# Cross-attention of a decoder step: each head's memory values are multiplied by its output weights once, instead of per token

**Trace summary.** One profiled execution on the slowest core, in us unless ns is written; L12 is line 12 of the kernel. 1 busy time (PEld: TensorE's weight loads), 2 busy tenths in 40 slices (PEclk: granted clock), 3 DMA queues, 4 the chain that ended last, 5 costly groups with the idle time before them and its releaser, 6 DMA issues.

```text
span 2268.5 us, 33173 instructions; the slowest of 8 cores (2253.2 to 2268.5 us)
## 1 busy us (share of the span) xinstructions
PE 2168.2 (96%) x13013; PEld 1109.8 (49%) x13264; DVE 877.5 (39%) x1323; ACT 473.2 (21%) x947; POOL 115.6 (5%) x219
## 2 busy tenths in 40 slices
PE   5999999999999999989998999999999999999998
PEld 2445555555554455544444544454444544445443
DVE  3434677752221142425374122404224042240417
ACT  2333456740000043321343000000000000000013
POOL 0000000000000000111110000000000000000000
PEclk8999999999999999999999999999999999999999
DMA  9433257878669837998982344333443334435324
GB/s 236 141 89 63 38 102 176 181 158 195 104 104 162 174 73 121 150 158 138 173 153 47 66 75 75 60 63 65 75 75 61 62 64 75 75 63 100 62 56 167
DMA packets 47398, 242.46 MB, mean 107 GB/s; under 512 B 5648, under 2 KB 8208, under 8 KB 25616
## 3 DMA queue, kind: packets, MB, share of 16 engines
q0 software_dynamic: 30960, 178.30, 47.3%
q1 hardware_dynamic: 16288, 62.03, 8.3%
HBM read 398.01 MB, written 20.59 MB: 185 GB/s over the span
## 4 chain that ended last, share of the span: by engine, by line
PE 88%; DMA 6%; DVE 2%; issue 2%; ACT 1%; DVEq 0%; SPq 0%; POOL 0%; another core or an unknown queue 0%; ACTq 0%; POOLq 0%
PE PS L342 43%; PE PS L1064 12%; PE PS L834 5%; PE PS L401 5%; PE PS L389 5%; PE PS L752 4%; PE PS L813 3%; PE PS L1037 2%; DMA RA<-cv 2%; PE PS L352 2%; DMA RX<-xs 2%; PE PS L374 1%; PE PS L682 1%; DMA RX<-xprev 1%; PE PS L668 1%
## 5 line engine op out<-in xcount | busy, mean ns | idle before, releaser
L342 PE MATMUL PS<-RH,SL 128*128 128x512 bf16 (+2 forms) x5504 | 920.0, 325 | 9.1 <-DVE RX L1605 2.0
L342 PEld LDWEIGHTS PS<-RH,SL 128*128 128x128 bf16 x5616 | 474.3, 98 | 451.5 <-issue 3.8
L1857 DVE TENSOR_TENSOR RA<-RA,PS 128x512 bf16<-128x512 f32 x132 | 65.3, 549 | 626.0 <-PE PS L342 624.2
L1064 PE MATMUL PS<-SL,RA 128*128 128x512 bf16 x1270 | 280.9, 379 | 2.2 <-DVE RA L1857 0.3
L1910 DVE TENSOR_TENSOR RX<-RX,PS 128x512 f32<-128x512 f32 x360 | 245.9, 687 | 72.5 <-PE PS L1064 52.2
L1424 ACT ACTIVATE RA<-PS 128x512 f32<-128x512 f32 x132 | 55.4, 492 | 908.0 <-PE PS L342 901.3
L1064 PEld LDWEIGHTS PS<-SL,RA 128*128 128x128 bf16 x1296 | 125.7, 98 | 154.7 <-issue 4.9
L389 PE MATMUL PS<-RH,SL 128*128 128x512 bf16 (+2 forms) x790 | 136.3, 324 | 3.0 <-DVE RA L1646 0.8
L752 PE MATMUL PS<-SL,RA 128*128 128x512 bf16 x564 | 126.2, 383 | 5.2 <-DVE RX L1744 4.4
L834 PE MATMUL PS<-SL,RA 128*128 128x512 bf16 x555 | 129.0, 385 | 1.6 <-issue 0.6
L1806 DVE TENSOR_TENSOR RX<-RX,PS 128x512 f32<-128x512 f32 x144 | 96.4, 686 | 51.8 <-PE PS L834 50.9
(11 more groups left out here) (196 smaller groups left out, 1560.9 us busy)
## 6 DMA issues: line engine op xcount, KB each, us to landing
SL<-w_in POOLq DMA_DIRECT2D x24, 1024.0 KB, 12.4
SL<-w_gate POOLq DMA_DIRECT2D x22, 1024.0 KB, 8.3
SL<-w_up POOLq DMA_DIRECT2D x22, 1024.0 KB, 8.0
SL<-w_down POOLq DMA_DIRECT2D x20, 1024.0 KB, 8.2
RA<-ck POOLq DMA_DIRECT2D x32, 512.0 KB, 10.5
RA<-cv POOLq DMA_DIRECT2D x32, 512.0 KB, 13.0
RX<-xp SPq DMA_DIRECT2D x13, 1024.0 KB, 7.6
RX<-xprev SPq DMA_DIRECT2D x8, 1024.0 KB, 18.0
```

The lines of the kernel that those rows point to most:

```text
L342: ins = pe.matmul(psf(k, b0 + i, n), w[:, kc, 128 * c:128 * c + 128], src[:, kc, t0:t0 + n], start=kc == 0, stop=kc == KC - 1)
L1064: ins = pe.matmul(psf(k, down_bank(n)), k.hid[:, g % 2, k_, 128 * t:128 * t + 128], w[:, k_, co:co + 512], start=k_ == 0, stop=k_ == 3)
L1857: dve.tensor_tensor(out=k.hid[:, g % 2, i % 4, t0:t0 + n], in0=k.gsb[:, t0:t0 + n], in1=psf(k, bank, n), op=ALU.mult).then_inc(*S["v_hid"] ...
```

**Starting point.**

| what | us |
|---|---|
| median of 3 runs (lowest to highest) | 2379.63 (2275.93 to 2609.79) |
| profiled execution | 2270.25 |
| its span on the slowest core | 2268.5 |
| PE busy | 2168.2 (96%) |
| DVE busy | 877.5 (39%) |
| ACT busy | 473.2 (21%) |
| DMA, mean over the span | 107 GB/s |

**Reference program.**

```python
def memory_kv(mem, ln_mem_g, w_mk, w_mv):
    hm = rmsnorm(mem, ln_mem_g)
    mk = (hm @ w_mk).reshape(B, N, XA_HEADS, XA_DIM)      # 4 heads of 512
    mv = (hm @ w_mv).reshape(B, N, XA_HEADS, XA_DIM)      # N = 256
    return mk, mv                                         # both are outputs too

def memory_xattn_sublayer(x, ln_g, w_xq, w_xo, mk, mv):
    h = rmsnorm(x, ln_g)
    q = (h @ w_xq).reshape(B, T, XA_HEADS, XA_DIM)
    s = jnp.einsum('bthd,bnhd->bhtn', q, mk) * (XA_DIM ** -0.5)
    p = jax.nn.softmax(s, axis=-1)
    o = jnp.einsum('bhtn,bnhd->bthd', p, mv).reshape(B, T, D_MODEL)
    return x + o @ w_xo

yp = memory_xattn_sublayer(yp, ..., mk_p, mv_p)                  # prompt tokens
ys = memory_xattn_sublayer(ys, ..., cache_mem_k, cache_mem_v)    # sample tokens
yp = ffn_sublayer(yp, ...); ys = ffn_sublayer(ys, ...)
```

**Modification.** For each head h, the 256 x 512 values times the 512 x 2048 rows of the output weights make a 256 x 2048 matrix; the softmax weights of the prompt tokens are then multiplied by it. Values are now stored transposed (their output layout and the host's packing of `w_mv` follow). The last pass takes heads 2 and 3 in one accumulation. Query steps of heads 2 and 3 are split in two, with a value tile behind each half. Cache blocks are taken two at a time, over four column groups of TensorE. There are 38 steps instead of 56. Two blocks of the first feed-forward projections and the last sample output move into the last two steps. The order of the weight blocks and the size of a cache block are unchanged. The diff, cut to its core:

```diff
-PHASES = (("xq", 1), ("xo", 0), ("xq", 2), ("xo", 1), ("xq", 3), ("xo", 2), ("xo", 3))
-NSTEP = 8 * len(PHASES)
-ATTN_AT = (0, 2, 4, 6, 9, 13, 17, 21, 25, 29, 33, 37, 40, 42, 44, 46)
-CACHE_AT = ((), (0,), (1,), (2, 3), (4,), (5,), (6, 7))
+STEPS = ([(("xq", 1, u), (), ((0, u),)) for u in range(8)]
+         + [(("xq", 2, u), ((0, 2 * u), (0, 2 * u + 1)) if u < 4 else (), ((1, 2 * u - 8), (1, 2 * u - 7)) if u >= 4 else ()) for u in range(8)]
+         + [(("xq", 3, u), ((1, 2 * u), (1, 2 * u + 1)) if u < 4 else (), ()) for u in range(8)]
+         + [(None, (), ((2, 2 * u), (2, 2 * u + 1))) for u in range(4)]
+         + [(None, (), tuple((3, 4 * u + i) for i in range(4))) for u in range(2)]
+         + [(None, ((3, u),), ()) for u in range(8)])
+NSTEP = len(STEPS)
+PAIR = NSTEP - 8
+ATTN_AT = tuple(range(0, 24, 2)) + (24, 25, 26, 27)
+M_FROM = (0, 4, 8, 12, 16, 20, 24, 30, 35, NSTEP)
+CSTEP = [(m, s - M_FROM[m]) for m in range(9) for s in range(M_FROM[m], M_FROM[m + 1])]
+SAMPLE_AT = {9: 0, 17: 1, 28: 2, 37: 3}
+def pairs_at(m, off):
+    if m == 8:
+        return ()
+    return {1: (0,), 2: (1,), 3: (2, 3)}.get(off, ()) if M_FROM[m + 1] - M_FROM[m] == 4 else (off - 1,) if 1 <= off <= 4 else ()
...
 def pe_mem_values(k, pe, cb):
-    for t in range(2):
...
-            ins = pe.matmul(psf(k, 4 + t), k.hmT[:, kc, 128 * t:128 * t + 128], k.vslot[s0 + kc // 8][:, kc % 8, :], start=kc == 0, stop=kc == KC - 1)
+    for m in range(4):
...
+            ins = pe.matmul(psf(k, 4 + c, 256), w[:, kc, 128 * c:128 * c + 128], k.hmT[:, kc, :], start=kc == 0, stop=kc == KC - 1)
...
+def pe_mem_out(k, pe, h, w, held):
+    nt, cb = divmod(w, 4)
+    b = 4 + w % 2
+    for j in k.wxo[h]:
+        pe.wait_ge(*W.landed(j))
+    sig, event = held[b]
+    pe.wait_ge(*S[sig].at(*event))
+    held[b] = ("a_b", (h, w))
+    wo = W.tile(k.wxo[h][cb // 2])
+    for kc in range(4):
+        ins = pe.matmul(psf(k, b), k.mvT[:, 4 * h + kc, 128 * nt:128 * nt + 128], wo[:, kc, 512 * (cb % 2):512 * (cb % 2) + 512], start=kc == 0, stop=kc == 3)
+    ins.then_inc(*S["p_b"].tick(h, w))
+def pe_pv_tile(k, pe, h, u, held):
+    heads = (h,) if h < 3 else (2, 3)
+    pe.wait_ge(*S["a_pT"].at(4 * h + u // 2))
+    pe.wait_ge(*S["a_b"].at(h, 7))
     for cb in range(4):
         b = xo_bank(h, u, cb)
         sig, event = held[b]
         pe.wait_ge(*S[sig].at(*event))
         held[b] = ("v_xo", (h, u, cb))
+        for hd in heads:
+            for nt in range(2):
+                ins = pe.matmul(psf(k, b), k.qo[hd % 2][:, 2 + nt, 128 * u:128 * u + 128], mem_out(k, hd)[:, nt, 512 * cb:512 * cb + 512],
+                                start=hd == heads[0] and nt == 0, stop=hd == heads[-1] and nt == 1)
+        ins.then_inc(*S["p_xo"].tick(h, u, cb))
...
 def pe_attn_scores(k, pe, i):
     if i > 0:
-        pe.wait_ge(*S["a_ex"].at(i - 1))
+        pe.wait_ge(*S["a_pT"].at(i - 1))
...
-def pe_attn_values(k, pe, i, e2):
...
-            ins = pe.matmul(psf(k, 5, 256, 256 * k_), k.mvb[:, nt, e0:e0 + 128], k.pT[:, i % 2, nt, :], start=nt == 0, stop=nt == 1)
...
+def pe_cache_keys(k, pe, hd, p):
+    for b in range(2):
+        pe.wait_ge(*S["d_c%d" % ((n + b) % 4)].at(n + b))
...
     for dc in range(4):
-        for i in range(2):
+        for g in range(4):
+            ins = pe.matmul(k.PS[32 * g:32 * g + 32, 6 + p // 2, 256 * (p % 2):256 * (p % 2) + 256], k.qo[hd % 2][:, dc, TP + 32 * g:TP + 32 * g + 32],
+                            kt[g // 2][:, g % 2, dc, :], start=dc == 0, stop=dc == 3)
+    ins.then_inc(*S["p_ss"].tick(hd, p))
...
+def pe_cache_values(k, pe, hd, p):
...
     for nt in range(2):
-        for i in range(2):
+        for g in range(4):
+            ins = pe.matmul(k.PS[32 * g:32 * g + 32, 7, :], k.psT[:, p, nt, 32 * g:32 * g + 32], vt[g // 2][:, g % 2, nt, :], start=p == 0 and nt == 0, stop=p == 3 and nt == 1)
...
 def pe_xa(k, pe):
+        if xq is not None and pvs:
+            for i in range(2):
+                pe_xq_half(k, pe, xq[1], xq[2], i, held)
+                pe_pv_tile(k, pe, *pvs[i], held)
         else:
+            if xq is not None:
+                pe_xq_half(k, pe, xq[1], xq[2], None, held)
+            for h, u in pvs:
+                pe_pv_tile(k, pe, h, u, held)
+        for h, w in outs:
+            pe_mem_out(k, pe, h, w, held)
+        for p in pairs_at(m, off):
+            (pe_cache_keys if m % 2 == 0 else pe_cache_values)(k, pe, m // 2, p)
+        if step in SAMPLE_AT:
+            pe_xo_sample(k, pe, SAMPLE_AT[step], held)
+        if step in FIRST_AT:
...
+            pe.wait_ge(*S["v_nev"].at(29))
+            pe_proj_tb(k, pe, j, 0, k.hT, TB[0], b).then_inc(*S["p_first"].tick(name, 0, 0))
+        if step >= PAIR + LAG:
...
+            pe_norm(k, pe, 26 + step - PAIR - LAG)
...
 def pe_ffn_first(k, pe, jg, ju, held):
-    pe_proj_tb(k, pe, jg, 0, k.hT, TB[0], FFN_FIRST[0][0]).then_inc(*S["p_first"].tick("gate", 0, 0))
-    pe_cache_turn(k, pe, 7)
     pe_norm(k, pe, 32)
     pe_norm(k, pe, 33)
-    pe_xo_tile(k, pe, 3, 8, held)
-    pe_proj_tb(k, pe, ju, 0, k.hT, TB[0], FFN_FIRST[1][0]).then_inc(*S["p_first"].tick("up", 0, 0))
...
 def act_attn_turn(k, act, i):
-    act.activation(out=k.pT[:, i % 2].rearrange("p c l -> p (c l)"), in_=psb(k, 4)[:, 0:512], func=AF.Copy).then_inc(*S["a_pT"].tick(i))
...
+    act.activation(out=k.qo[hd % 2][:, 2:4, 256 * r:256 * r + 256], in_=psb(k, 3)[:, 0:512].rearrange("p (c l) -> p c l", c=2),
+                   func=AF.Copy).then_inc(*S["a_pT"].tick(i))
+def act_mem_out(k, act, h, w):
+    act.wait_ge(*S["p_b"].at(h, w))
+    act.activation(out=mem_out(k, h)[:, nt, 512 * cb:512 * cb + 512], in_=psf(k, 4 + w % 2), func=AF.Copy).then_inc(*S["a_b"].tick(h, w))
...
     for step in range(NSTEP):
-        m, off = divmod(step, 7)
-        for b in CACHE_AT[off]:
+        for _ in range(2 * len(pairs_at(*CSTEP[step]))):
             if n < 64:
                 cache(n)
             n += 1
```

More of the change, by code:

```diff
@@ L251, in declare @@
     k.osb = sfb[:, 1024:1536]
+    k.pn = [oof.bitcast(BF16)[:, 4096:4608].rearrange("p (t n) -> p t n", t=2), sfb[:, 1536:2048].rearrange("p (t n) -> p t n", t=2)]
+    k.osT = k.RA[:, 8 * T + 8192:8 * T + 8704].rearrange("p (c l) -> p c l", c=4)
+    k.xn3 = [q[:, 0:2, 0:1024] for q in k.qo]
     k.hid = k.RA[:, 0:8 * T].rearrange("p (a k t) -> p a k t", a=2, k=4)
@@ L264, in order_cache @@
     k.freed = {k.wxq[0]: -2, k.wxq[1]: -1}
-    for p, (what, hd) in enumerate(PHASES):
-        for i in range(2):
-            k.freed[(k.wxq[2 * hd:] if what == "xq" else k.wxo[hd])[i]] = 8 * p + (4 * i + 3 if what == "xq" else 7)
+    for step, (xq, _, _) in enumerate(STEPS):
+        if xq is not None:
+            k.freed[k.wxq[2 * xq[1] + xq[2] // 4]] = step
+        if step in SAMPLE_AT:
+            for j in k.wxo[SAMPLE_AT[step]]:
+                k.freed[j] = step
     for j in range(k.wxo[3][1] + 1, len(k.W.blocks)):
@@ L271, in order_cache @@
         hd, i = divmod(n, 16)
-        k.used["cache", n] = ("p_ss", (hd, i)) if i < 8 else ("p_sv", (hd, i - 8))
+        k.used["cache", n] = ("p_ss", (hd, i // 2)) if i < 8 else ("p_sv", (hd, (i - 8) // 2))
 def order_weights(k):
@@ L299, in order_weights @@
     xq_blocks(0)
[L300 to L304, removed]
+    for h in range(4):
+        if h < 3:
+            xq_blocks(h + 1)
+        k.wxo.append([w.down(k.w_xo, h, i) for i in range(2)])
     k.wgate, k.wup, k.wdown = [], [], []
@@ L366, in pe_norm @@
     S = k.S
-    pe.wait_ge(*(S["a_xn"] if n % 2 == 0 and n > 16 else S["v_xn"]).at(n))
+    pe.wait_ge(*(S["a_xn"] if n % 2 == 0 and n > 16 or n >= 26 else S["v_xn"]).at(n))
     if n > 26:
@@ L791, with pe_xq_half @@
 XQ_FIRST = ((1, 3, 4), (2, 0, 5))
-FFN_FIRST = ((7, 0, 2), (6, 1, 3))
+FFN_FIRST = ((2, 0, 6), (3, 1, 7))
+FIRST_AT = (PAIR + 6, PAIR + 7)
 def xo_bank(h, u, cb):
-    return (4 * u + cb) % (4 if h == 3 else 3)
-def pe_xq_half(k, pe, hd, u, held):
+    if h == 3:
+        return (4 * u + cb) % 2
+    return (4, 5, 1 if u < 8 and u // 2 % 2 == 0 else 0)[(4 * u + cb) % 3]
+def pe_xq_half(k, pe, hd, u, part, held):
     S, W = k.S, k.W
@@ L804, in pe_xq_half, with mem_out @@
     w = W.tile(j)
-    pe.wait_ge(*W.landed(j))
     tbs = ((0, TB[0]),) if half == 0 else ((1, TB[1]), (2, TB[2]))
[L807 to L811, removed]
+    if part != 1:
+        pe.wait_ge(*W.landed(j))
+        for bank, _ in tbs:
+            sig, event = held[bank]
+            pe.wait_ge(*S[sig].at(*event))
+            held[bank] = ("a_qx", (hd, c, half))
+    for kc in range(KC) if part is None else range(8 * part, 8 * part + 8):
         for bank, (t0, n) in tbs:
             ins = pe.matmul(psf(k, bank, n), w[:, kc, 128 * (c % 2):128 * (c % 2) + 128], k.hT[:, kc, t0:t0 + n], start=kc == 0, stop=kc == KC - 1)
-    ins.then_inc(*S["p_q"].tick(hd, c, half))
-    k.used[j] = ("p_q", (hd, c, half))
-def pe_xo_tile(k, pe, h, u, held):
+    if part != 0:
+        ins.then_inc(*S["p_q"].tick(hd, c, half))
```

(143 more changed lines are left out.)

127 lines of the change are left out of this document (56 added, 71 removed).

**Predicted.** TensorE bounds attention before; afterwards loads (280 us at full share) exceed its 277 us. Of some 53 us saved on TensorE about half is given back, 25 to 28 us remain of 2270: 2244 us, between 2214 and 2270.

**Outcome.** The changed kernel takes 2288.82 us against 2275.93 us before, in the median of five runs each. The changed kernel is slower by 0.75%, about 17 us, though it has fewer matmuls.

The account below looks back on a forecast made before the run.

Parts of the forecast that it names:

- the give-back: Attention stage: about half of TensorE's saving is lost again to waits on loads, leaving 25 to 28 us.
- a floor of 280 us: Attention stage: the load queue's 47.51 MB at a full share of the 16 engines need about 280 us.
- 277 us of TensorE work: Attention stage: the 330 us before, less 53 us saved on TensorE, were it still the bound.
- The prediction's own comparison for the query steps: Query steps: 12 MB per 8 steps at 170 GB/s want 70 us against some 55 us of matmuls.
- Its strongest way to slower: Cache ring: each of 32 pairs exposes 3 us, 96 against 53 saved, 2313 us; slower by over 2% given 0.06.
- The saving on TensorE: Whole change: about 50 to 55 us less on TensorE, were it still the bound.
- the prediction's terms for the output, value and cache matmuls: Attention stage: 128 fewer output matmuls save 29 us, 128 value matmuls gone 19.5, cache matmuls over four column groups about 11.
- For softmax waits: Short steps 24 to 27, one turn each step with little work between: "some" loss, no size given.
- a 4.2 us wait and of the slow block behind it: Last stretch: the 4.2 us wait goes, and so does a following block's slowness, 5.1 instead of 3.6 us.

**Why the prediction was wrong.**

The forecast was 2244 us, faster by 1.2%, with 2214 to 2270 as its range; 2288.8 us were measured, slower by 0.75%. It was right that loads would hold TensorE up at the cache blocks, in the steps of the query projections, and so take back a part of what it saves. How much they take, by which mechanism, and what the final stretch does were not. Below, the first stretch is the time from the first query matmul to the last eight token tiles, and the final stretch that from there to the end of the first feed-forward blocks. "At a quarter" are kernels that load a quarter of some blocks and compute on old data for the rest.

- **Main cause: TensorE waits for cache blocks, above all for the one pair in four that is asked for too late.** The new schedule uses four pairs of cache blocks in four steps, the third and the fourth in one step, from a ring that holds two pairs. The fourth can be loaded only when the second has been used, one step earlier: on one core its load was issued 4.8 us before TensorE wanted it, and TensorE went on 10.5 us after the issue. TensorE's waits on cache blocks rose from 4.8 to 33.9 us (mean of the cores). With only the fourth pair of each four at a quarter the kernel took 2265.9 us, 23 us less than the changed kernel; with only the first pair at a quarter, 5.5 instead of 6.3 MB less through the queue, about 2285 us, 4 us less, which is not clear of noise.
- **The step that failed: the give-back was sized from the queue's rate.** The prediction took 47.51 MB at a full share as a floor of 280 us, set it against 277 us of TensorE work, and let about half of the saving, 25 to 28 us, be lost to it. With all cache blocks but the first four at a quarter the changed kernel took about 2248 us, so their loads cost it 40 us or more, while they cost the kernel before 12 us (2263 us with the same blocks at a quarter). Nor was the queue full throughout: its share in the changed kernel's first stretch was 0.90, as before, on core 1 between 0.41 and 1.04 in stretches of 25 us. It stood idle until the ring had room (GpSimd's issue for one cache pair had waited 13.4 us for TensorE's matmuls on an earlier pair), and was full, at 1.05, during the wait at a fourth pair. A sum over the whole stage sees neither. The prediction's own comparison for the query steps, 70 us of loads against 55 us of matmuls in eight steps, would have given 45 us if carried through all 24 steps; its total booked little more than half of that. Its strongest way to slower, that pairs held to a ring of two expose their landing, named the mechanism; it was taken for all 32 pairs at 3 us each and judged unlikely, while in truth it hit mostly one pair in four, at up to 8.4 us.
- **The clock was left out of the waits.** The granted clock in the first stretch fell from 1.00 to 0.92. Behind a wait of 5.72 us the same eight matmuls took 1.04 instead of 0.61 us, at a granted clock of 0.50 instead of 1.00, that is at 1.2 instead of 2.4 GHz. TensorE's busy time in this stretch was 253.6 us with the waits (core 1) and 244.4 us with all cache blocks at a quarter (core 3), some 9 us for the same matmuls. The Trainium skill describes this in "TensorE: Matmul & The Clock Gate", section "HAM oscillation — how this bites in real kernels": matmul work that waits for a load between its pieces starts each of them at the low clock. The trace agrees for the longer waits: on core 1 the matmuls behind the seven waits of 3.5 to 6.9 us took 0.90 to 1.05 us, while those behind the one of 1.29 us took 0.62 us, as without a wait.
- **The saving on TensorE was put too high.** 50 to 55 us less were expected. With the cache blocks at a quarter in both kernels, its busy time in the first stretch fell from 283.4 to 244.4 us, 39 us, where the prediction's terms for the output, value and cache matmuls come to 60. Counted from start to start, the output matmuls saved 21 us instead of 29, since each that is left costs 243 instead of 220 ns; the prompt's value matmuls 14 instead of 19.5, since their spans overlap the next instruction; the cache matmuls 7.5 instead of 11. Of the 39 us, 16 were lost to new idle time (6 us before, 22 after): some 9 to softmax turns and 3.4 to output weights that are now wanted earlier. For softmax waits the prediction wrote "some"; what its total leaves for them, 8 to 13 us, was about right. The first stretch gained 23 us.
- **The final stretch was credited with the wrong sign.** The prediction counted the disappearance of a 4.2 us wait and of the slow block behind it as a gain of 5.7 us. The stretch grew from 78.2 to 84.5 us: the last eight tiles' sums have two PSUM banks instead of four, so TensorE waits 1.4 us in most tiles for VectorE's add, which stands behind a normalisation of 2.29 us, and a tile takes 6.6 us instead of 5.0 to 5.7. The other two banks had gone to the feed-forward blocks that moved forward, and the prediction did not ask whose banks those took. With four banks again the stretch was 78.5 us, and the kernel about 2284 us. So even then nothing was gained: the 4.2 us wait went, but the waits for the last normalisations grew from 6.8 to 10.3 us.

Taken together, by the stretches: 23 us gained where the cache loads don't bind, 31 us lost to them (37 in the changed kernel less 6 in the kernel before), 6 us lost in the final stretch; 15 us longer, beside about 17 us of measured time.

What stays open: how the 16 us by which the first stretch is longer with only the fourth pair at a quarter than with all cache blocks at a quarter divide between the other pairs' turn-round and the queue's rate. With the attention's weights at a quarter and every cache block whole the kernel took about 2271 us, with 21.6 us of waits left, so the queue's other load has a share in how late the fourth pair lands. And no run asked for the fourth pair earlier with all its bytes, so what a better order alone would give back is not shown.

**What to carry to other kernels.**

Before a stage is made shorter, look up for each block of a ring when it can first be asked for (the use that frees its place) and when it is wanted, and set the time between against the measured landing under load; bytes over rate only tell whether it could work in the best order. Two uses of a ring in one step cut that time for the second, here to 4.8 us where the landing took 10.5. And when work is moved forward into a pipeline, see whose buffers it takes: two PSUM banks fewer cost 6 us here, more than the 4.2 us wait that the move removed.

**What was not expected of the hardware.**

With all eight cores loading, the 16 DMA engines of a core are full when the loads that cast from f32 to bf16 write 159 to 184 GB/s: that is the range of all stretches of 25 us with a share over 1 from 875 to 1175 us of the changed kernel. Core 1 in one of the slowest, and core 4 in the fastest:

```profile
925.00:950.00 25.00, 20.87 (x136) 10.37 (x136) 6.31 (x13) 8.77 (x25) 3.02 (x6) 0.86 1.02 160
...
1150.00:1175.00 25.00, 17.45 (x105) 7.07 (x106) 9.91 (x17) 9.19 (x23) 3.20 (x6) 1.00 1.04 184
```

An f32 source means twice that read, 318 to 368 GB/s (worked out). The page's totals bear out the factor of two: twice the load queue's 178.30 MB, plus the other queue's 62.03 MB less the 20.59 MB that were written to HBM, are 398.0 MB, and 398.01 MB were read.

```profile
q0 software_dynamic: 30960, 178.30, 46.1%
q1 hardware_dynamic: 16288, 62.03, 8.2%
...
HBM read 398.01 MB, written 20.59 MB: 183 GB/s over the span
```

The Trainium skill gives about 358 GB/s as the limit of the memory for one core in "DMA: Bandwidth & Descriptors", section "Specifications". The trace agrees: the figure lies within the range above.
